# A hybrid decoder layer on eight cores: loads, casts, masks and modulation pieces moved in the engines' orders

**Profile.** How to read it: one execution, slowest core, us unless ns; L and a number is a source line. 1 busy time by engine, 2 the same in 40 slices (tenths; PEclk the granted TensorE clock), 3 DMA queues, 4 the chain that set the end, 5 groups by cost and what they waited for, 6 DMA issues and landing times.

```text
span 995.2 us, 16916 instructions; the slowest of 8 cores (986.7 to 995.2 us)
## 1 busy us (share of the span) xinstructions
PE 817.3 (82%) x6111; PEld 566.2 (57%) x6120; DVE 402.0 (40%) x835; ACT 309.9 (31%) x616; POOL 226.8 (23%) x254
## 2 busy tenths in 40 slices
PE   0168998999786997849006999999999999999995
PEld 0145776787665865626003656565565655666784
DVE  0123755646548562714002225315423431543432
ACT  1123443423632324513003224413522531441321
POOL 3413333243343424202002111110211201011001
PEclk9999999999798998979656999999999999999998
DMA  9999736343221115881992003002100300300101
GB/s 159 210 193 171 117 100 130 66 126 107 65 88 43 66 44 132 141 174 31 172 174 71 1 0 128 1 1 74 55 1 5 123 2 1 106 2 1 64 2 43
DMA packets 31265, 79.34 MB, mean 80 GB/s; under 512 B 2112, under 2 KB 24400, under 8 KB 25552
## 3 DMA queue, kind: packets, MB, share of 16 engines
q0 software_dynamic: 5328, 37.78, 22.8%
q1 hardware_dynamic: 25856, 40.49, 12.3%
HBM read 95.92 MB, written 20.12 MB: 117 GB/s over the span
## 4 chain that ended last, share of the span: by engine, by line
PE 67%; DMA 14%; DVE 6%; issue 5%; ACT 3%; POOL 3%; another core or an unknown queue 1%; DVEq 0%; POOLq 0%; ACTq 0%; SPq 0%
PE pb L517 24%; PE pb L499 22%; PE pb L269 8%; PE pb L459 6%; DMA x1d<-mem 5%; DMA mem<-w_in 5%; DMA mem<-x1d 4%; PE pb L308 3%; PE pb L406 1%; DVE mem L939 1%; PE pb L339 1%; DVE mem L995 1%; POOL mem L1220 1%; DVE mem L905 1%
## 5 line engine op out<-in xcount | busy, mean ns | idle before, releaser
L499 PE MATMUL pb<-mem 128*128 128x384 bf16 (+1 forms) x1536 | 244.0, 321 | 69.8 <-DVE mem L1031 69.8
L499 PEld LDWEIGHTS pb<-mem 128*128 128x128 bf16 x1536 | 151.6, 99 | 161.3 <-issue 77.8
L517 PE MATMUL pb<-mem 128*128 128x384 bf16 (+1 forms) x1536 | 236.9, 317 | 0.0
L517 PEld LDWEIGHTS pb<-mem 128*128 128x128 bf16 x1536 | 150.3, 98 | 85.7
L1031 DVE SCALAR_TENSOR_TENSOR mem<-pb,mem 128x384 bf16<-128x384 f32 (+1 forms) x192 | 102.0, 535 | 182.9 <-ACT mem L675 182.8
L269 PE MATMUL pb<-mem 128*128 128x256 bf16 (+1 forms) x1440 | 164.6, 276 | 13.0 <-DMA mem<-w_in 12.8
L269 PEld LDWEIGHTS pb<-mem 128*128 128x128 bf16 x1440 | 139.1, 102 | 38.7 <-issue 21.5
L675 ACT ACTIVATE mem<-pb 128x384 f32<-128x384 f32 (+1 forms) x192 | 90.0, 471 | 142.6 <-PE pb L499 83.1
L1043 DVE SCALAR_TENSOR_TENSOR mem<-pb,mem 128x384 f32<-128x384 f32 x40 | 24.7, 618 | 151.5 <-PE pb L517 151.5
L682 ACT ACTIVATE mem<-mem 128x384 f32<-128x384 f32 (+1 forms) x48 | 24.2, 505 | 184.0 <-DVE mem L1043 158.5
L459 PE MATMUL pb<-mem 128*128 128x256 bf16 (+1 forms) x576 | 63.4, 271 | 4.1 <-POOL mem L1220 4.0
(11 more groups left out here) (118 smaller groups left out, 715.5 us busy)
## 6 DMA issues: line engine op xcount, KB each, us to landing
mem<-w_ada POOLq DMA_DIRECT2D x12, 1024.0 KB, 16.0
mem<-xpT SPq DMA_DIRECT2D x8, 1024.0 KB, 11.1
x1d<-mem SPq DMA_DIRECT2D x16, 512.0 KB, 3.4
mem<-w_up POOLq DMA_DIRECT2D x8, 1024.0 KB, 13.4
mem<-w_down POOLq DMA_DIRECT2D x8, 1024.0 KB, 32.9
mem<-x1d SPq DMA_DIRECT2D x5, 1536.0 KB, 7.2
yT<-mem SPq DMA_DIRECT2D x10, 768.0 KB, 3.5
mem<-w_in POOLq DMA_DIRECT2D x6, 1024.0 KB, 62.9
```

Source lines behind the costliest of these rows:

```text
L499: ins = e.matmul(pbs[f % 4][:, 0:T], lhsT=w[:, kc, :], rhs=h2T[b % 2][:, kc, 0:T], start=(kc == 0), stop=(kc == 7))
L517: ins = e.matmul(pbs[4 + g % 3][:, 0:T], lhsT=w[:, k, :], rhs=aT[:, k, 0:T], start=(k == 0), stop=(k == 31))
```

**Starting point.**

| what | us |
|---|---|
| median of 3 runs | 999.76 (996.27 to 1037.92) |
| the profiled execution | 996.77 |
| its span, slowest core | 995.2 (cores: 986.7 to 995.2) |
| TensorE matmul busy | 817.3 (82%) |
| VectorE busy | 402.0 (40%) |
| ScalarE busy | 309.9 (31%) |
| GpSimd busy | 226.8 (23%) |

**Reference program.**

```python
mod = (silu(c) @ w_ada + b_ada)[:, None, :]
sh1, sc1, g1, sh2, sc2, g2 = split(mod, 6)           # 1024 each
h = rmsnorm(x, norm1_g) * (1 + sc1) + sh1
q, k, v, gz, r, bg, cg, hin = split(h @ w_in)         # 256,256,512,16,512,512,512,512
logd = log_sigmoid(gz @ w_gate_up + b_gate) / 16
# gated linear attention, 4 heads, dk 64, dv 128:
#   S_t = diag(exp(logd_t)) S_{t-1} + k_t^T v_t,  o_t = q_t S_t   (sample sequences start from a stored S)
o = rmsnorm(o, gla_norm_g) * silu(r)
u = cg * hin; yc = bg * conv3(u)
x = x + g1 * (concat([o, yc]) @ w_out)                # x1
h = rmsnorm(x, norm2_g) * (1 + sc2) + sh2
x = x + g2 * (square(relu(h @ w_up)) @ w_down)        # 1024 -> 4096 -> 1024
y = rmsnorm(x, final_g)
```

**Modification.** In the engines' lists: the load of the first MLP block's x1 is issued when SyncE handles block 6, not 7. The load of w_up's last piece moves from the end of step 8 to step 9, behind the state products. The casts of the sample's states to bf16 (step 5) move behind the output norm's logarithms and exponentials. Of the sixteen masks of the sample's keys (step 6, block 5) the odd ones move to ScalarE. The w_ada pieces of steps 1 to 4 are multiplied one right after the other, into two parts of one PSUM bank. The `up` tiles ahead of the last output projection are 12 to 15, not 12 to 19.

```diff
@@ -274,12 +274,12 @@
                 if n == 0:
                     e.wait_ge(sem("s_w%d" % g), 16)
 
-            def mod(q, bank):
+            def mod(q, bank, c0=0):
                 e.wait_ge(sem("s_ad%d" % (q if q < 4 else q % 2)), 16 if q < 4 else 16 * (q // 2))
                 rb = adab[q] if q < 4 else adab[q % 2]
                 for cc in range(4):
                     for kc in range(8):
-                        ins = e.matmul(pbs[bank][:, cc * 17:(cc + 1) * 17], lhsT=rb[:, kc, cc * 128:(cc + 1) * 128], rhs=scT[:, kc, :],
+                        ins = e.matmul(pbs[bank][:, c0 + cc * 17:c0 + (cc + 1) * 17], lhsT=rb[:, kc, cc * 128:(cc + 1) * 128], rhs=scT[:, kc, :],
                                        start=(kc == 0), stop=(kc == 7))
                 ins.then_inc(sem("p_mod"), 1)
 
@@ -418,7 +418,8 @@
                 chunk2(n, wb, 2 * half, 2 + half).then_inc(sem("p_B"), 1)
 
             def rnd(r):
-                e.wait_ge(sem("d_km"), 2 * r + 2)
+                e.wait_ge(sem("d_km"), r + 1)
+                e.wait_ge(sem("a_km"), r + 1)
                 if r == 0:
                     e.wait_ge(sem("a_kt"), 2 * IS + 2)
                 elif r == 1:
@@ -569,6 +570,7 @@
                 if 1 <= n <= 4:
                     e.wait_ge(sem("a_el"), 2 * n + 2)
                     mod(2 + 2 * n, 4)
+                    mod(3 + 2 * n, 4, 68)
                 if G:
                     omm(m)
                 if not P:
@@ -583,9 +585,6 @@
                     rproj(n, 1)
                     if sm:
                         rnd(5)
-                if 1 <= n <= 4:
-                    e.wait_ge(sem("d_mod"), 3 + 2 * n)
-                    mod(3 + 2 * n, 4)
                 if n + 1 < NB:
                     if 1 <= n <= 4:
                         e.wait_ge(sem("d_mod"), 4 + 2 * n)
@@ -597,7 +596,7 @@
                 if G:
                     ss(m, n)
                 if not P:
-                    for f in range(12, 20):
+                    for f in range(12, 16):
                         up(0, f)
                 if P:
                     kqproj(n, 0)
@@ -611,7 +610,7 @@
                 if G:
                     outp(m)
             for b in range(NMB):
-                for f in range(20 if b == 0 else 0, 32):
+                for f in range(16 if b == 0 else 0, 32):
                     up(b, f)
                     if f == 1 and b:
                         fss(b - 1)
@@ -687,6 +686,14 @@
                 e.activation(out=naccf[:, 0:T], in_=pbs[7][:, 0:T], func=AF.Ln, scale=1.0 / D, bias=eps_t).then_inc(sem("a_fl"), 1)
                 e.wait_ge(sem("a_fl"), b + 1)
                 e.activation(out=naccf[:, 0:T], in_=naccf[:, 0:T], func=AF.Exp, scale=-0.5).then_inc(sem("a_nf"), 1)
+
+            def kmask(s):
+                wait_pos(e, "p_kvs", s - 2)
+                if s == 1:
+                    e.wait_ge(sem("a_kt"), 2 * IS + 2)
+                    e.wait_ge(sem("q_us"), 1)
+                e.activation(out=km[s % 3].rearrange("p a b c -> p (a b c)"), in_=fl(KZ, 512, BF16), func=AF.Copy,
+                             scale=vec[:, VSM + s:VSM + s + 1]).then_inc(sem("a_km"), 1)
 
 
             cT, ct2 = fl(HIN, 136), fl(HIN + 1024, 136)
@@ -702,6 +709,7 @@
             for n in range(NB + 1):
                 m = n - 1
                 P, G = n < NB, n > 0
+                sm = m == IS
                 if P:
                     T = BT[n]
                     e.wait_ge(sem("p_gz"), n + 1)
@@ -722,10 +730,12 @@
                     if m == 0:
                         e.wait_ge(sem("q_ms"), 1)
                     if m == IS + 1:
-                        e.wait_ge(sem("d_km"), 16)
+                        e.wait_ge(sem("d_km"), 8)
                     kp = r4(pb5b[:, 0:256 * nk(m)], 2 * nk(m), 2)
                     for hh in range(2):
                         e.activation(out=kz[:, 0:2 * nk(m), hh, hh * 64:(hh + 1) * 64], in_=kp[:, :, hh, :], func=AF.Copy).then_inc(sem("a_kt"), 1)
+                    if sm:
+                        kmask(1)
                 if n == 8:
                     for kc in range(4, 8):
                         sq2(0, kc)
@@ -759,6 +769,9 @@
                         cl, el_o = V(fl(CUM, 512)[:, 7:8], [[128, 2], [8, 16]]), eqlb[n % 2][:, :, :]
                     e.activation(out=el_o, in_=cl, func=AF.Exp, scale=-1.0 / 16).then_inc(sem("a_eq"), 1)
                     e.activation(out=fl(EL, 2 * T), in_=fl(CUM, 2 * T), func=AF.Exp, scale=1.0 / 16).then_inc(sem("a_eq"), 1)
+                    if sm:
+                        kmask(3)
+                        kmask(5)
                 if not P:
                     for f in range(4, 8):
                         relu(0, f)
@@ -768,10 +781,8 @@
                         if k == 0:
                             wait_pos(e, "q_og", CH(m))
                         e.activation(out=og[k], in_=pbs[7 if k == 0 else 5][:, :], func=AF.Square).then_inc(sem("a_osq"), 1)
-                if n == IS:
-                    for g in range(4):
-                        e.wait_ge(sem("s_stg%d" % g), 16)
-                        e.activation(out=Ssbf[:, 4 * g:4 * g + 4, :], in_=stage[:, 4 * g:4 * g + 4, :], func=AF.Copy).then_inc(sem("a_sb"), 1)
+                if sm:
+                    kmask(7)
                 if not P:
                     for f in range(8, 12):
                         relu(0, f)
@@ -787,6 +798,9 @@
                         e.activation(out=er, in_=er, func=AF.Ln, bias=1.0).then_inc(sem("a_er1"), 1)
                         e.wait_ge(sem("a_er1"), c0 + 2)
                         e.activation(out=er, in_=er, func=AF.Exp, scale=-1.0).then_inc(sem("a_er"), 1)
+                        if sm and i == 0:
+                            kmask(9)
+                            kmask(11)
                         if i == 0 and n + 1 < NB:
                             nln(n + 1, 4)
                         if i == 0 and n == 8:
@@ -798,6 +812,13 @@
                         e.activation(out=og[k], in_=pbs[bank][:, :], func=AF.Ln, scale=1.0 / 128, bias=eps_t).then_inc(sem("a_oln"), 1)
                         e.wait_ge(sem("a_oln"), CH(m) + k + 1)
                         e.activation(out=og[k], in_=og[k], func=AF.Exp, scale=-0.5).then_inc(sem("a_ors"), 1)
+                if n == IS:
+                    for g in range(4):
+                        e.wait_ge(sem("s_stg%d" % g), 16)
+                        e.activation(out=Ssbf[:, 4 * g:4 * g + 4, :], in_=stage[:, 4 * g:4 * g + 4, :], func=AF.Copy).then_inc(sem("a_sb"), 1)
+                if sm:
+                    kmask(13)
+                    kmask(15)
                 if n == 7:
                     for kc in range(4):
                         sq2(0, kc)
@@ -825,10 +846,10 @@
 
 
         def vector(e):
-            def modv(q, bank):
-                e.wait_ge(sem("p_mod"), q + 1)
+            def modv(q, bank, c0=0):
+                e.wait_ge(sem("p_mod"), q + 1 if q < 4 else q + 2 - q % 2)
                 v, sub = q // 2, q % 2
-                e.tensor_tensor(out=modT[:, v, 4 * sub:4 * sub + 4, :], in0=r3(pbs[bank][:, 0:68], 4),
+                e.tensor_tensor(out=modT[:, v, 4 * sub:4 * sub + 4, :], in0=r3(pbs[bank][:, c0:c0 + 68], 4),
                                 in1=V(vec[:, VB + 4 * q:VB + 4 * q + 1], [[1, 4], [0, 17]]), op=ALU.add).then_inc(sem("d_mod"), 1)
 
             def modscale(v, col, q):
@@ -892,9 +913,8 @@
                     e.wait_ge(sem("a_sb"), 4)
                 st = stage[:, 2 * r:2 * r + 2, :]
                 e.tensor_tensor(out=st, in0=r3(pbs[5 + r % 2][:, :], 2), in1=st, op=ALU.add).then_inc(sem("d_sadd"), 1)
-                for s in (2 * r + 3, 2 * r + 4):
-                    if s < 16:
-                        kmask(s)
+                if r < 6:
+                    kmask(2 * r + 4)
 
             def scan(n):
                 T = BT[n]
@@ -1077,8 +1097,8 @@
                     for k in range(nk(m)):
                         att(m, k)
                     if sm:
-                        for s in range(3):
-                            kmask(s)
+                        kmask(0)
+                        kmask(2)
                     else:
                         for k in range(nk(m)):
                             if not P:
@@ -1097,6 +1117,7 @@
                         rnd(2)
                     if 1 <= n <= 4:
                         modv(2 + 2 * n, 4)
+                        modv(3 + 2 * n, 4, 68)
                     z(n)
                     if sm:
                         rnd(3)
@@ -1107,10 +1128,8 @@
                     srf(n, 0)
                     if sm:
                         rnd(4)
-                    if 1 <= n <= 4:
-                        modv(3 + 2 * n, 4)
-                        if n == 4:
-                            modscale(4, VN2, 10)
+                    if n == 4:
+                        modscale(4, VN2, 10)
                     if n + 1 < NB:
                         nm(n + 1)
                     srf(n, 1)
```

(9 more changed lines are left out.)

**Estimate beforehand.** It took TensorE's in-order work in the nine steps, and from step 8 the transfers, as bounds; 6 + 3 + 3 + 7 + 19 = 38 us off 996 to 1000 gave about 960 us, 946 to 980 in 8 of 10 cases.

**Effect.** Change in run time: -3.8%.

| what | before | after |
|---|---|---|
| median us | 999.20 (996.27 to 1037.92) | 960.13 (959.12 to 962.12) |
| span of the profiled execution, slowest core | 995.2 | 959.4 |
| span, median of the eight cores | 990.95 | 955.55 |
| TensorE matmul busy | 817.3 | 811.6 |

The ratio is 0.9621, with a 95% interval of 0.9591 to 0.9651: 3.8% faster.

A forecast was written before the change was run, and what follows sets the result against it.

The forecast's parts named there:

- The order of the w_up load and the tile split: Step 9: GpSimd's 22.20 us store wait leaves the path, four up tiles behind the projection give 5.2; 19 of 27.4 us counted.
- the order's term: Step 9: GpSimd stands 22.20 us before the last w_up load, for block 7's store; that wait leaves the path.
- The reason for taking off 8 us: Step 9: transfers have only about 24 us of gap, and GpSimd still waits for block 7's store ahead of the projection's products.
- The pairs: Steps 1 to 4: w_ada adds come earlier, shortening the norm's sum matmul's 7.9 us wait for VectorE; 6 us.
- The casts out of step 5's chain: Step 5: four ScalarE casts of the states, 3.78 us, leave the chain when put behind the norm's work; 3 us.
- The masks on ScalarE: Step 6: VectorE's masks (L894) stand on the chain, 0.58 to 0.60 us several times; half on ScalarE give 3 us.
- The load of x1 a step earlier: After step 7: the chain's 7.24 us wait for the x1 load goes, as it has landed a step earlier; 7 us.
- Behind the last projection nothing changes: After step 9: store and reload of x1, 31.11 and 29.75 us, beside w_down, still hold ScalarE and so TensorE.
- The case of no gain, 986 us,: Block 7's store lands as late, w_up and w_down loads collide: 986 us; chance of within 2% 0.12.
- the first four terms: Pairs 6 us, casts 3, masks 3, x1 load 7; in the no-gain case only these remain, half absorbed.

**Why the prediction was right, and where a step missed.**

The kernel went from 999.20 to 960.13 us; the forecast was 960, from a sum of 38 us. The main cause is the order around the last w_up load in GpSimd's list, with the split of the up tiles: 17.6 of the 35 us by which the median core became shorter. Second come the w_ada pairs (two pieces multiplied one right after the other) with 10.0 us, third the load of x1 with 7.2.

Apart from the up tiles the prediction counted waits alone. Measured, TensorE's idle time fell by 21.7 us over steps 1 to 9 and four up tiles moved behind the last projection, 5.2 us; the other 7.9 us came from a higher granted clock for the same matmuls, a term that the sum did not have. On the median core 34.7 of the 38 us were won, and the medians of the times are 39.1 us apart. That the total lay so near is in part luck.

- **The order of the w_up load and the tile split, counted 19 us (27.4 with an allowance taken off): measured 17.6.** Before, GpSimd waited for the store of block 7 ahead of the state products that VectorE waited for, so TensorE stood still, for 10.45 us on one core. With the order of the load changed alone, step 9 shortened from 50.99 to 38.53 us, 12.5 us. With the changed kernel's tiles put back to 12 to 19 it lengthened from 33.35 to 38.53, 5.2 us, exactly the term counted for the split. The size of the order's term was therefore too large: 22.20 us of store wait stood on the chain, but part of it passed beside up tiles that TensorE had to run anyway. TensorE's own idle time in the step was 10.6 us, which went, and its matmuls ran 1.9 us faster, together the 12.5.
- **The reason for taking off 8 us failed in part.** It was that the transfers have only about 24 us of gap (the shares it was read from, 0.88, 0.41 and 1.01 of 40 us each, leave 28) and that GpSimd still stands in front of the products the projection needs. The transfers took nothing back: store and reload behind the projection took 61.18 us before and 61.23 after. The wait ahead of the projection is real on the slowest core (2.68 us), but with the load moved behind those products the stretch took 33.32 us against 33.35: on a median core it cost nothing. So the 19 came near the 17.6 by luck: what made the 22.20 us smaller was not the transfers but the up tiles beside the wait.
- **The pairs, counted 6 us: measured 10.0.** The step that was mis-sized took the wait alone, 7.9 us over four steps. That wait went, but the output projection's wait for GpSimd grew from 0.9 to 4.1 us, so idle time fell by 5.3 us, which is near the 6. What was missing is the clock: granted 0.97 before over these steps and 1.00 after, and four matmuls of the head norm's sum behind the wait fell from 3.50 to 1.98 us. The same matmuls took 4.7 us less. With the pairs alone in the kernel before, the four steps took 148.40 us as well.
- **The casts out of step 5's chain, counted 3 us: measured 2.1**, for the whole step, in which idle time fell by 1.4 us and busy time by 1.0 (each a median by itself). The casts were not run alone, but step 5 took 33.64 and 33.58 us in the two further kernels without their move (only the pairs, only the w_up load), and 30.71 to 31.55 us in all five kernels with it.
- **The masks on ScalarE, counted 3 us: the step failed, the sign was wrong.** It took L894 for VectorE's masks. L894 is the addition to the states (0.67 us), which stayed on VectorE; the masks are L886. With all masks put back on VectorE in the changed kernel, step 6 took 48.08 us against 49.41: half of the masks on ScalarE cost 1.3 us on the median core. A mask takes 0.72 us there, and stands in order behind that engine's exponentials and logarithms.

The waits of TensorE in step 6, core 0 (engine line, releaser: total, times, longest), with half of the masks on ScalarE:

```profile
PE pb L434 <- ACT mem L695: 9.5, 4, 3.2
```

and with all masks back on VectorE:

```profile
PE pb L433 <- DVE mem L885: 9.8, 7, 3.4
```

The wait did not go, it changed its releaser. TensorE's idle time in the step was the same, 10.7 us in the kernel before and in the changed one and 10.6 with the masks back. What differs is the time of its matmuls, 38.75 us at a granted clock of 0.90 against 37.47 at 0.93. In the four kernels with masks on ScalarE (the changed kernel and three made from it) 8 of the 32 cores were quicker: there the clock was 0.93 or 0.96 and the step took 46.4 to 47.3 us. So 1.3 us is the loss of a median core and 0.7 that of the mean. Which position of the waits gives which clock was not tried.

- **The load of x1 a step earlier, counted 7 us: measured 7.2** in step 8. The 7.24 us were ScalarE's wait; TensorE's idle time fell by 4.5 us and its busy time by 2.6, with the clock from 0.93 to 1.00, so the close match is again two terms and not one. With the load back at its old place in the changed kernel, step 8 took 9.1 us more, 7.8 with step 9, and the ratio to before went from 0.9621 to 0.9691.
- **Behind the last projection nothing changes: right**, 61.23 us against 61.18, and then 463.61 against 463.70.
- **The case of no gain, 986 us,** was to leave the first four terms, 19 us, half absorbed. Half of them gives 988 to 989 us from 998. It did not come: the transfers absorbed nothing that shows.

So the sum held because errors cancelled: 4 us too little for the pairs, 4.3 too much for the masks, 1.4 too much for step 9, 0.9 too much for the casts. Step 7 lost 0.8 us, with single cores at 37.0 or at 38.6 us in both kernels. The difference is the clock: TensorE's idle time is 2.3 to 2.5 us on all cores, and its busy time about 34.6 us at a granted clock of 1.00 or about 36.3 at 0.96. What decides between the two was not tried; with masks on ScalarE 24 of 32 cores were at the longer one, and without them 15 of 32.

**What to carry to other kernels.**

In an engine's in-order list, a wait for a far transfer belongs behind everything that others wait for, not where the load it guards would like to start: moving one such wait won 12.5 us. A short wait of TensorE can cost more than its length, because the matmuls behind it can run at a lower clock: here 7.9 us of such waits were worth 10.0 us, though 3.2 us of waiting came back at another place. So split a step into idle and busy time before and after, and price both. Before a row is priced, look up what its line does, and read the stretch on more than the slowest core: the first gave me a wrong sign here, the second two wrong expectations.

**What the hardware showed that I had not expected.**

**A VectorE mask beside a GpSimd product.** The same two masks (bf16 to bf16, 128x512 each) took 0.60 us when GpSimd had nothing to do and 1.42 to 1.99 us when one or two products of GpSimd of 1.0 to 1.1 us ran. VectorE's timeline before, core 0:

```profile
297.30 1.99 DVE L886 TENSOR_SCALAR mem<-mem 128x512 bf16<-128x512 bf16 x2
...
306.31 1.42 DVE L886 TENSOR_SCALAR mem<-mem 128x512 bf16<-128x512 bf16 x2
...
309.03 0.60 DVE L886 TENSOR_SCALAR mem<-mem 128x512 bf16<-128x512 bf16 x2
```

and GpSimd's in the same execution:

```profile
297.04 1.04 POOL L1195 TENSOR_TENSOR mem<-mem 128x512 f32<-128x512 f32 x1 [1.01 <-DVE mem L922]
298.04 1.09 POOL L1226 TENSOR_TENSOR mem<-mem 128x512 f32<-128x512 f32 x1
...
306.53 1.05 POOL L1226 TENSOR_TENSOR mem<-mem 128x512 f32<-128x512 f32 x1 [0.36 <-DVE mem L894]
```

The first pair stands beside GpSimd's two products of 2.1 us together, the second beside the third, the last beside none. (Another pair, at 316.46, took 2.87 us beside GpSimd products that ran from 315.37 to 319.18.) The Trainium skill, "SBUF — State Buffer", section "SBUF: two separate sides", says that VectorE in some modes and GpSimd take a shared pair of ports by an exclusive lock held for the whole instruction. The trace fits it, by these numbers; which mode the masks ran in it does not show.

**A store beside weight loads.** Block 7's 1 MB store kept the chain for 24.07 us, and the last block's for 32.04, while half of such a store takes 3.5 us in the median of all:

```profile
x1d<-mem SPq DMA_DIRECT2D x16, 512.0 KB, 3.5
```

Both are issued with w_up or w_down loads in flight, and the transfer share of the stretch behind the last projection is 0.94. The Trainium skill, "DMA: Bandwidth & Descriptors", section "Queues, rings and completion order", says that each DMA engine goes round between the queues that have work, a packet at a time. The trace fits that: the 1 MB in 32.04 us are about 33 GB/s (an estimate from these two numbers) of the 158 GB/s that this core's transfers moved in the same 32.04 us, so the store and the loads progressed together. No run here took the loads away to show it.
